# Eight-core decoder block: each 1 MB weight piece fetched as 256 rows of 4 KB in place of 128 rows of 8 KB

## The chip, the cores and the metric

The kernel runs on all eight NeuronCores of one Trainium2 chip. Each core has its own TensorE (PE), VectorE (DVE), ScalarE (ACT), GpSimd (POOL) and SyncE (SP), its own on-chip memory of 128 partitions, and 16 DMA engines that bring data from the chip's main memory (HBM). The cores do not talk to each other. The metric is the device time of the slowest core in microseconds (us), as the median of several runs.

## The reference, cut to what matters

The input is 256 tokens of 2048 float32 features. One decoder layer is computed: a wide projection `w_in`, two token mixers side by side (sparse attention, and a Mamba-2 state-space scan), a gated merge, an output projection, and then an expert layer in which every token picks 16 of 16384 experts for each of 8 heads.

```python
h = rmsnorm(x, attn_norm[l])
proj = h @ w_in[l]
q, kv, nsa_g, z, xbc, dt, merge_g = split_columns(proj, IN_SIZES)
o_nsa = native_sparse_attention(q, kv, nsa_g, ...)
o_ssm = mamba2_mixer(z, xbc, dt, ...)
g = jax.nn.sigmoid(merge_g.reshape(B, S, 2, D) + gate_bias[l])
merged = g[:, :, 0] * (o_nsa @ w_branch_nsa[l]) + g[:, :, 1] * (o_ssm @ w_branch_ssm[l])
x = x + merged @ w_out[l]
x = x + peer_ffn(rmsnorm(x, ffn_norm[l]), peer_w_q[l], peer_sub_keys[l], peer_u[l], peer_v[l])
...
ue = u[eb]                                             # rows of 2048 floats, chosen by token
act = gelu(einsum('btd,bthkd->bthk', hb, ue))
out = einsum('bthk,bthkd->btd', gb * act, v[eb])
```

All weights are float32. Every core reads every weight of the projections (about 180 MB), and its own tokens' rows of the expert tables `u` and `v` (64 gathers of 128 rows of 8 KB).

## The kernel before, in words

Each core owns 32 of the 256 tokens. Keys, values and the state-space inputs are needed for all tokens up to its own, and each core computes these for itself; all other products are computed for its own 32 tokens alone.

**The stream.** All weights come in one list, `STREAM`, of 181 pieces: a first small one of 128 rows of 5 KB (`small`), and 180 pieces of 1 MB, each stored in HBM as 128 rows of 8 KB, one row for each partition. SP walks the list in one loop (lines 320 to 324) and puts piece n into slot n mod 9 of `ring`, a ring of nine slots of 8 KB per partition. From the tenth piece on SP first waits until the piece that held the slot has been used (`piece_used`), and each landed piece raises the semaphore `landed` of its slot by 16. The order of the list is fixed by `stream_order`.

**The users of a piece.** The order on PE is the order of the list. There are two sorts of pieces:

- 44 heavy ones (`cmpk`, `cmpv`, `slck`, `wink`, `v`, `b`, `x`), whose products are taken over all 256 tokens at more than one rounding of float32: ACT writes a rounded copy (line 778), DVE the rest (line 1037), and PE multiplies three times, in 48 matmuls of 128x256 at line 356 for a feature tile, and 24 of 128x512 at line 373 for a `v` piece.
- 136 others. Most of them are for the core's own 32 tokens: PE takes the piece straight from the ring, with 8 matmuls of 128x512 at line 397 in most cases (`q`, `z`, `mg0`, `mg1`, `bn`, `bs`, `wo`, `wqa`, `wqb`).

In the first two thirds of the list a heavy piece is followed by one or two of the others. The last 16 `bs`, 16 `wo`, 8 `wqa` and 8 `wqb` pieces have nothing heavy between them.

**The experts.** When the stream is through, the same ring takes the rows of `peer_u` and `peer_v`: POOL issues 64 gathers (line 766), DVE forms a dot product for each `u` gather (line 1423) and PE adds up the `v` rows (line 735).

**Other loads.** The tokens `x` come first on SP's queue, as four transfers of 128 rows of 4 KB (line 319; in HBM the rows are 16 KB apart, and each transfer takes a quarter of each). ACT issues four loads of constants, whose rows are 0.5 KB to 2.2 KB long. POOL issues some small ones.

Of the kernel before, what the change touches and what calls it, by code (L numbers as in the profile page):

```python
# [29 lines left out]
P = 128  # L30
CORES = 8
D = 2048
KT = D // P
# [25 lines left out]
EXPERTS = PASSES * TOPK  # L59

PIECE = 2048
SLOTS = 9
SMALL = SH + 3 * HEADS

# [51 lines left out]
def shape_constants():  # L116
    r = np.arange(P)
    keep = np.zeros((P, C_END), np.float32)
    keep[:, C_IDENT:C_IDENT + P] = np.eye(P)
    keep[:, C_ONES:C_ONES + P] = 1  # L120
    keep[:, C_TRI:C_TRI + P] = r[:, None] <= r[None, :]
    keep[:, C_SAME:C_SAME + P] = r[:, None] % OWN == r[None, :] % OWN
    keep[:, C_IOTA:C_IOTA + 16] = np.arange(16)[None, :]
    t = np.arange(OWN)
    keep[:, C_EYE:C_EYE + OWN] = r[:, None] + (ST - 1) * P == OWN_AT + t[None, :]
    return keep


def core_tables(core):

    pad = S - OWN * (core + 1)
    table = np.zeros((P, T_END), np.float32)
    place, t = np.arange(S), np.arange(P) % OWN
    seen = (place[None, :] >= pad) & (place[None, :] <= OWN_AT + t[:, None])
    table[:, T_MASK:T_MASK + S] = np.where(seen, 0, NEG)
    block = np.arange(NC) * CS - pad
    ok = (block[None, :] >= 0) & (block[None, :] + CB - 1 <= OWN_AT - pad + t[:, None])
    table[:, T_CB:T_CB + NC] = np.where(ok, 0, NEG)
    table[:, T_C01:T_C01 + NC] = ok
    r = np.arange(P)  # L140
    for st in range(ST):
        at = r[:, None] + st * P
        table[:, T_TRI + st * OWN:T_TRI + (st + 1) * OWN] = (at >= pad) & (at <= OWN_AT + np.arange(OWN)[None, :])
    half = ROPE // 2
    inv = np.float32(THETA) ** (-np.arange(half, dtype=np.float32) / np.float32(half))
    ang = np.maximum(place - pad, 0).astype(np.float32)[None, :] * inv.astype(np.float32)[:, None]
    key_table = np.concatenate([np.tile(np.cos(ang), (2, 1)), np.concatenate([-np.sin(ang), np.sin(ang)])], axis=1)
    own = ang[:, OWN_AT:].T
    table[:, T_QCOS:T_QCOS + half] = np.tile(np.cos(own), (J, 1))
    table[:, T_QSIN:T_QSIN + half] = np.tile(np.sin(own), (J, 1))  # L150
    return table, key_table.astype(np.float32)
# [26 lines left out]
def build(nc, a):  # L178
    with ExitStack() as ctx:
        def sb(name, n, dt=F32, stack=ctx):  # L180
            return stack.enter_context(nc.sbuf_tensor(name + "_sb", [P, n], dt))

        def sem(name):
            return ctx.enter_context(nc.semaphore(name))
# [3 lines left out]
        with ExitStack() as as_rounded:  # L188
            ring_lo = sb("ring_lo", SLOTS * PIECE, F32R, as_rounded)
            h_hi = sb("h_hi", KT * S, F32R, as_rounded)  # L190
        ring = sb("ring", SLOTS * PIECE)
        late = sb("late", KT * S)
        w_hi = sb("w_hi", 2 * PIECE, F32R)
        h_lo = sb("h_lo", KT * S, F32R)
# [38 lines left out]

        def slot_ap(n, width=PIECE):
            at = (n % SLOTS) * PIECE
            return ring[:, at:at + width]
# [23 lines left out]

        landed = [sem(f"landed{k}") for k in range(SLOTS)]
        gathered = [sem(f"gathered{k}") for k in range(SLOTS)]
        piece_used = sem("piece_used")
# [6 lines left out]
        def ev(name):  # L270

            if name not in E:
                E[name] = sem(name)
            return E[name]
# [9 lines left out]
        def lo_ap(n):  # L284
            at = (n % SLOTS) * PIECE
            return ring_lo[:, at:at + PIECE]
# [29 lines left out]
        @block.sync  # L316
        def _(sp):
            for c in range(4):
                sp.dma_start(tok[:, c * 1024:(c + 1) * 1024], a["x_T"][:, c * 1024:(c + 1) * 1024]).then_inc(x_in[c], 16)
            for n, (kind, i) in enumerate(STREAM):  # L320
                if n >= SLOTS:
                    sp.wait_ge(piece_used, n - SLOTS + 1)
                width = KT * SMALL if kind == "small" else PIECE
                sp.dma_start(slot_ap(n, width), a[kind][i]).then_inc(landed[n % SLOTS], 16)
            sp.wait_ge(ev("out_ready"), 1)
            sp.dma_start(a["out"], h2_row).then_inc(ev("stored"), 16)
            sp.wait_ge(ev("stored"), 16)
# [1128 lines left out]
def feature_tiles(w):  # L1456

    return w.reshape(KT, P, -1, P).transpose(2, 1, 0, 3).reshape(-1, P, KT * P)


def row_tiles(w, per):

    return w.reshape(KT // per, per, P, -1).transpose(0, 2, 1, 3).reshape(KT // per, P, -1)


def own_layout(x):

    return x.reshape(OWN, J, COLS).transpose(1, 0, 2).reshape(P, COLS)


def columns(x):
    return x.reshape(-1, P).T


def spread(x):
    return np.broadcast_to(x, (P, x.shape[-1]))


def lay_out(x, attn_norm, w_in, gate_bias, nsa_cmp_pos, nsa_cmp_w1, nsa_cmp_b1, nsa_cmp_w2, ssm_conv_w, ssm_conv_b,
            ssm_dt_bias, ssm_a_log, ssm_d, ssm_norm, w_branch_nsa, w_branch_ssm, w_out, ffn_norm, peer_w_q,  # L1480
            peer_sub_keys, peer_u, peer_v, final_norm):

    at = np.cumsum([0, HEADS * HD, 6 * GROUPS * HD, 3 * HEADS, D, (X_T + 2 * B_T) * P, SH, 2 * D])
    q, kv, gates, z, xbc, dt, merge = (w_in[0][:, at[n]:at[n + 1]] for n in range(7))
    branch = lambda b, c: kv[:, (b * 2 + c) * GROUPS * HD:(b * 2 + c + 1) * GROUPS * HD]
    gates = gates.reshape(D, GROUPS, R, 3).transpose(0, 2, 1, 3).reshape(D, 3 * HEADS)
    cw = ssm_conv_w[0].reshape(CONV, X_T + 2 * B_T, P)
    par = np.concatenate([
        columns(attn_norm[0]), cw.transpose(2, 1, 0).reshape(P, -1), columns(ssm_conv_b[0]), nsa_cmp_b1[0].T,
        nsa_cmp_pos[0].transpose(2, 0, 1).reshape(P, 2 * CB), spread(ssm_dt_bias[0]), spread(ssm_a_log[0]),  # L1490
        spread(ssm_d[0]), nsa_cmp_w2[0].transpose(1, 0, 2).reshape(P, 2 * P)], axis=1)
    assert par.shape[1] == V_END
    shared = {
        "small": row_tiles(np.concatenate([dt, gates], axis=1), KT),
        "cmpk": feature_tiles(branch(0, 0)), "cmpv": feature_tiles(branch(0, 1)),
        "slck": feature_tiles(branch(1, 0)), "wink": feature_tiles(branch(2, 0)),
        "v": np.concatenate([row_tiles(branch(b, 1), 4) for b in (1, 2)]),
        "w1": nsa_cmp_w1[0].reshape(2, 4, 8, P, P).transpose(1, 3, 2, 0, 4).reshape(4, P, PIECE),
        "x": feature_tiles(xbc[:, 0:X_T * P]), "b": feature_tiles(xbc[:, X_T * P:(X_T + B_T) * P]),
        "c": row_tiles(xbc[:, (X_T + B_T) * P:], 4),  # L1500
        "q": row_tiles(q, 1), "z": row_tiles(z, 1), "mg0": row_tiles(merge[:, 0:D], 1), "mg1": row_tiles(merge[:, D:], 1),
        "bn": row_tiles(w_branch_nsa[0], 1), "bs": row_tiles(w_branch_ssm[0], 1), "wo": row_tiles(w_out[0], 1),
        "wqa": row_tiles(peer_w_q[0][:, 0:D // 2], 2), "wqb": row_tiles(peer_w_q[0][:, D // 2:], 2),
        "peer_u": peer_u[0], "peer_v": peer_v[0],
        "sub_keys": peer_sub_keys[0].transpose(3, 0, 1, 2).reshape(P, 2 * PH * NKEY),
        "const": shape_constants(), "par": par,
        "blocks": (np.arange(J)[:, None] == np.arange(P)[None, :] // OWN).astype(np.float32),
        "row_par": np.concatenate([p.reshape(J, COLS) for p in (gate_bias[0, 0], gate_bias[0, 1], ssm_norm[0], ffn_norm[0],
                                                                final_norm)], axis=1),
    }  # L1510
    shared = {("w_" + n if n in AT_KINDS else n): np.ascontiguousarray(w) for n, w in shared.items()}
    each = []
    for core in range(CORES):
        table, key_table = core_tables(core)
        own = x[0][core * OWN:(core + 1) * OWN]
        seen = np.concatenate([np.zeros((OWN_AT - core * OWN, D), np.float32), x[0][:(core + 1) * OWN]])
        each.append({"x": np.ascontiguousarray(seen.T.reshape(KT, P, S).transpose(1, 0, 2).reshape(P, KT * S)),
                     "own_x": np.ascontiguousarray(own_layout(own)), "table": table,
                     "key_table": key_table})
    return shared, each  # L1520


AT_KINDS = {kind for kind, _ in STREAM}
# [17 lines left out]
```

## Time and profile before

| | |
|---|---|
| median of 3 runs | 813.93 us (812.67 to 814.02) |
| span of the profiled execution, slowest core (6) | 812.1 us |
| spans of the eight cores | 797.1 to 812.1 us |
| PE busy | 567.8 us (70%) |
| DVE, ACT, POOL busy | 331.7, 171.7, 78.9 us |
| moved by DMA | 261.67 MB, mean 322 GB/s |
| chain that ended last | DMA 51%, PE 34%, DVE 8% |

The span is the time from the first to the last instruction of core 6. Of the profiled execution no other time than this span is shown; the three timed runs lie 0.6 to 1.9 us above it, and all sums below are made against the span.

The profile's DMA row gives the mean busy share of the 16 DMA engines in each of 40 slices, and the GB/s row what they moved. A share near 1 with a steady rate says that the queue of transfers was never empty. The chain that ended last is followed back from the last instruction: where it names a DMA, everything behind it waited for that transfer to land; where it names PE, PE had all its data and was the one that others waited for.

### The profile page before, as it was taken

To read this page: it belongs to the slowest core of one execution; us is meant where nothing else is said; L and a number is where in the kernel's file an instruction comes from. 1 tells how busy PE (TensorE), PEld (TensorE's weight loads), DVE (VectorE), ACT (ScalarE), POOL (GpSimd) and SP (SyncE) were. 2 spreads that over 40 slices of the span, in tenths; PEclk is the share of its full clock that TensorE was granted. 3 is DMA by queue.
4 is the path that set the end of the run, shared out by engine and by line. 5 is a ranking of instruction groups with operands and counts; after the bars stand their busy time and mean duration, and the time that the engine had idled before them with its cause. 6 is when DMAs were issued, how large, how long until landed. Compare 5 with 4: busy or idle time off the path is not lost.

```text
span 812.1 us, 9439 instructions; the slowest of 8 cores (797.1 to 812.1 us)
## 1 busy us (share of the span) xinstructions
PE 567.8 (70%) x4069; PEld 345.4 (43%) x4069; DVE 331.7 (41%) x506; ACT 171.7 (21%) x233; POOL 78.9 (10%) x78
## 2 busy tenths in 40 slices
PE   2699988988789999999999756656543333222333
PEld 0577766875456877878888210002210000000000
DVE  5922753432453554564554100001237533434333
ACT  3522221333222653222531200000102000000001
POOL 1200000000000000000000000000033623322310
PEclk9999998999988888888999785655655555555555
DMA  8999999999999999999999999999999999999994
GB/s 247 333 328 337 338 331 339 336 340 337 335 336 332 339 335 305 284 293 329 316 294 293 311 335 335 335 333 339 337 336 337 333 333 342 335 322 341 335 333 161
DMA packets 36873, 261.67 MB, mean 322 GB/s; under 512 B 4208, under 2 KB 4340, under 8 KB 5472
## 3 DMA queue, kind: packets, MB, share of 16 engines
q1 hardware_dynamic: 26784, 191.77, 72.2%
q0 software_dynamic: 9568, 68.47, 25.0%
q10 hardware_dynamic: 480, 0.83, 0.4%
q8 instruction: 32, 0.52, 0.3%
q14 instruction: 9, 0.07, 0.0%
HBM read 260.79 MB, written 0.26 MB: 321 GB/s over the span
## 4 chain that ended last, share of the span: by engine, by line
DMA 51%; PE 34%; DVE 8%; ACT 3%; issue 2%; POOL 1%; DVEq 0%; SPq 0%; POOLq 0%
PE bank L356 19%; DMA ring_sb<-peer_u,expert_sb 11%; DMA ring_sb<-peer_v,expert_sb 10%; PE bank L397 7%; DMA ring_sb<-w_wo 6%; DMA ring_sb<-w_v 5%; DMA ring_sb<-w_wink 5%; DMA ring_sb<-w_wqa 3%; PE bank L373 3%; DMA ring_sb<-w_slck 2%; DMA ring_sb<-w_b 2%; DMA ring_sb<-w_bs 2%; ACT w_hi_sb L778 2%; DMA ring_sb<-w_cmpv 2%; POOL ring_sb L766 1%
## 5 line engine op out<-in xcount | busy, mean ns | idle before, releaser
L1037 DVE TENSOR_TENSOR ring_lo_sb<-ring_sb,w_hi_sb 128x2048 fp32r<-128x2048 f32 x44 | 100.7, 2289 | 142.8 <-ACT w_hi_sb L778 142.6
L735 PE MATMUL bank<-ring_sb,pick_sb 128*32 128x512 f32 x256 | 61.9, 1060 | 130.0 <-DMA ring_sb<-peer_v,expert_sb 114.1
L778 ACT ACTIVATE w_hi_sb<-ring_sb 128x2048 fp32r<-128x2048 f32 x44 | 84.1, 1910 | 241.2 <-PE bank L356 82.9
L1423 DVE CUSTOM_DVE_ANT_0 ring_sb<-ring_sb,kT_sb 128x2048 f32<-128x2048 f32 x32 | 73.4, 2292 | 114.2 <-DMA ring_sb<-peer_u,expert_sb 114.2
L397 PE MATMUL bank<-ring_sb,late_sb 128*32 128x512 f32 (+1 forms) x512 | 77.5, 738 | 50.6 <-DMA ring_sb<-w_wo 18.3
L356 PEld LDWEIGHTS bank<-h_hi_sb,w_hi_sb 128*128 128x128 f32 x576 | 74.3, 201 | 39.5 <-issue 37.4
L356 PE MATMUL bank<-h_hi_sb,w_hi_sb 128*128 128x256 f32 x576 | 81.6, 297 | 8.7 <-ACT w_hi_sb L778 8.7
L735 PEld LDWEIGHTS bank<-ring_sb,pick_sb 128*32 128x32 f32 x256 | 6.7, 140 | 185.0 <-DMA ring_sb<-peer_v,expert_sb 168.9
L356 PE MATMUL bank<-h_hi_sb,ring_lo_sb 128*128 128x256 f32 x576 | 77.3, 289 | 0.3 <-DVE ring_lo_sb L1037 0.3
L356 PE MATMUL bank<-h_lo_sb,w_hi_sb 128*128 128x256 f32 x576 | 77.4, 289 | 0.0
L356 PEld LDWEIGHTS bank<-h_hi_sb,ring_lo_sb 128*128 128x128 f32 x576 | 74.0, 200 | 0.5 <-DVE ring_lo_sb L1037 0.5
L356 PEld LDWEIGHTS bank<-h_lo_sb,w_hi_sb 128*128 128x128 f32 x576 | 74.2, 201 | 0.0
L397 PE MATMUL bank<-ring_sb,h_end_sb 128*32 128x512 f32 x512 | 68.5, 655 | 0.0
L397 PEld LDWEIGHTS bank<-ring_sb,late_sb 128*32 128x32 f32 x512 | 16.4, 142 | 108.0 <-DMA ring_sb<-w_wo 40.6
L766 POOL DMA_INDIRECT ring_sb<-peer_u,expert_sb x32 | 36.3, 1136 | 192.3 <-DVE expert_sb L1409 145.4
L983 ACT ACTIVATE act_row_sb<-dot_sb 128x1 f32<-128x1 f32 x32 | 6.4, 202 | 170.2 <-DVE dot_sb L1423 170.2
L753 POOL DMA_DIRECT2D late_sb<-row_par x1 | 0.5, 518 | 411.3 <-PE bank L356 411.3
L766 POOL DMA_INDIRECT ring_sb<-peer_v,expert_sb x32 | 33.1, 1034 | 70.7 <-DVE dot_sb L1423 60.6
L1220 DVE TENSOR_SCALAR conv_buf_sb<-bank,par_sb 128x256 f32<-128x256 f32 x20 | 10.9, 543 | 65.1 <-PE bank L356 65.1
L1222 DVE SCALAR_TENSOR_TENSOR conv_buf_sb<-bank,par_sb,conv_buf_sb 128x255 f32<-128x255 f32 (+2 forms) x60 | 28.9, 482 | 2.1
L397 PEld LDWEIGHTS bank<-ring_sb,h_end_sb 128*32 128x32 f32 x512 | 14.4, 114 | 29.2 <-issue 27.2
L373 PE MATMUL bank<-w_hi_sb,h_hi_sb 128*128 128x512 f32 x64 | 18.0, 427 | 9.0 <-ACT w_hi_sb L778 7.1
(242 smaller groups left out, 472.8 us busy)
## 6 DMA issues: line engine op xcount, KB each, us to landing
ring_sb<-w_mg SPq DMA_DIRECT2D x32, 1024.0 KB, 21.6
ring_sb<-w_q SPq DMA_DIRECT2D x16, 1024.0 KB, 17.4
ring_sb<-w_z SPq DMA_DIRECT2D x16, 1024.0 KB, 21.9
ring_sb<-w_x SPq DMA_DIRECT2D x16, 1024.0 KB, 9.9
ring_sb<-w_bn SPq DMA_DIRECT2D x16, 1024.0 KB, 8.7
ring_sb<-w_bs SPq DMA_DIRECT2D x16, 1024.0 KB, 15.6
ring_sb<-w_wo SPq DMA_DIRECT2D x16, 1024.0 KB, 26.2
ring_sb<-w_v SPq DMA_DIRECT2D x8, 1024.0 KB, 20.6
```

What stands on the lines that cost most here:

```text
L356: mm = pe.matmul(bank[o % 2][:, 0:S], w[:, k * P:(k + 1) * P], x[:, k * S:(k + 1) * S], start=(part == 0 and k == 0), stop=(part == 2 and ...
L373: mm = pe.matmul(bank[st][:, :], x[:, kt * S + st * P:kt * S + (st + 1) * P], w[:, k * 512:(k + 1) * 512], start=(quarter == 0 and part == ...
L397: mm = pe.matmul(b[j * OWN:(j + 1) * OWN, 0:cols], lhs(kt), w[:, at:at + cols], start=(kt == 0), stop=(kt == KT - 1 and kind not in bias_r ...
L735: mm = pe.matmul(bank[0][j * OWN:(j + 1) * OWN, :], pick[:, (e % 4) * OWN:(e % 4 + 1) * OWN], slot_ap(n)[:, j * COLS:(j + 1) * COLS], star ...
L753: pool.dma_start(norm_rows, a["row_par"][:, 2 * COLS:]).then_inc(ev("norms_in"), 16)
L766: pool.indirect_dma_start(slot_ap(n), None, a["peer_" + kind], bass.IndirectOffsetOnAxis(ap=expert[:, e:e + 1], axis=0))\
L778: return act.activation(out, x, ACT.Copy)
L983: act.activation(act_row[:, e:e + 1], dot[:, e:e + 1], ACT.Gelu).then_inc(ev("acted"), 1)
L1037: v.tensor_tensor(lo_ap(n), slot_ap(n), hi_of(m).bitcast(F32), ALU.subtract).then_inc(lo_ready, 1)
L1220: st(v.tensor_scalar(out, u[:, 0:S], w(CONV - 1), par[:, V_CBI + tile:V_CBI + tile + 1], ALU.mult, ALU.add))
L1222: ins = v.scalar_tensor_tensor(out[:, back:S], u[:, 0:S - back], w(CONV - 1 - back), out[:, back:S], ALU.mult, ALU.add)
L1423: v.tensor_tensor_reduce(out=slot_ap(n), in0=slot_ap(n), in1=h_rep, scale=1.0, scalar=0.0, op0=ALU.mult, op1=ALU.add, accum_out=dot[:, e:e ...
```

## The change: how a weight piece lies in HBM, and the shape of its transfer

On the host the function `halves` lays each 1 MB piece out as two blocks. The first holds the first 4 KB of each of the 128 rows one after the other, the second the last 4 KB. In the kernel the transfer's destination is the same 8 KB per partition, seen as two halves of 1024 floats, and its source is the two blocks with the partition put first. So each transfer names 256 runs of 4 KB where it named 128 of 8 KB. The small first piece, `x`, the constants and the gathers are as they were.

```diff
+HALVES = 2
...
             for n, (kind, i) in enumerate(STREAM):
                 if n >= SLOTS:
                     sp.wait_ge(piece_used, n - SLOTS + 1)
-                width = KT * SMALL if kind == "small" else PIECE
-                sp.dma_start(slot_ap(n, width), a[kind][i]).then_inc(landed[n % SLOTS], 16)
+                if kind == "small":
+                    sp.dma_start(slot_ap(n, KT * SMALL), a[kind][i]).then_inc(landed[n % SLOTS], 16)
+                else:
+                    sp.dma_start(slot_ap(n).rearrange("p (h c) -> p h c", h=HALVES),
+                                 a[kind][i].rearrange("h p c -> p h c")).then_inc(landed[n % SLOTS], 16)
...
+def halves(w):
+
+    return w.reshape(-1, P, HALVES, PIECE // HALVES).transpose(0, 2, 1, 3)
...
+    shared = {n: halves(w) if n in AT_KINDS and n != "small" else w for n, w in shared.items()}
```

No instruction is added, dropped or moved on any engine. On SP's queue the transfers stand in the same places with another shape. Before, at the start of the program (`w_` names are the weights by kind):

```order
L319 DMA tok_sb<-x 128x1024 x4
L324 DMA ring_sb<-w_small 128x1280
L324 DMA ring_sb<-w_cmpk 128x2048
L324 DMA ring_sb<-w_q 128x2048 x2
L324 DMA ring_sb<-w_cmpk 128x2048
```

And with the change, at the same place:

```order
L320 DMA tok_sb<-x 128x1024 x4
L325 DMA ring_sb<-w_small 128x1280
L327 DMA ring_sb<-w_cmpk 128x2x1024
L327 DMA ring_sb<-w_q 128x2x1024 x2
L327 DMA ring_sb<-w_cmpk 128x2x1024
```

Only the shape (128x2x1024 for 128x2048) and the line numbers differ.

## Rows read from the trace of the kernel before

**Rows 1.** The page: spans, DMA share and rate in 40 slices of 20.3 us.

```profile
span 812.1 us, 9439 instructions; the slowest of 8 cores (797.1 to 812.1 us)
...
DMA  8999999999999999999999999999999999999994
GB/s 247 333 328 337 338 331 339 336 340 337 335 336 332 339 335 305 284 293 329 316 294 293 311 335 335 335 333 339 337 336 337 333 333 342 335 322 341 335 333 161
```

**Rows 2.** Chain of waits, core 6: start us, us, what; four pieces of it.

```profile
220.85 20.15 DMA ring_sb<-w_v
...
261.55 17.85 DMA ring_sb<-w_b
...
324.38 6.62 PE bank L356 x48
...
417.97 5.96 PE bank L356 x48
424.14 0.99 PE bank L397 x8
425.14 5.94 PE bank L356 x48
...
475.81 16.40 DMA ring_sb<-w_bs
...
551.07 26.73 DMA ring_sb<-w_wqa
577.84 1.98 PE bank L397 x16
```

**Rows 3.** Stretches, core 6: window, us, busy us by engine, PE clock, DMA share, GB/s.

```profile
340.00:360.00 20.00, 20.00 (x148) 16.01 (x147) 11.38 (x15) 5.20 (x6) 0.00 (x0) 0.81 0.98 295
...
420.00:440.00 20.00, 20.00 (x164) 16.98 (x163) 11.07 (x15) 5.21 (x6) 0.00 (x0) 1.00 1.00 297
440.00:460.00 20.00, 17.03 (x98) 8.71 (x100) 2.38 (x5) 4.78 (x10) 1.61 (x3) 0.83 0.99 296
460.00:480.00 20.00, 14.95 (x220) 5.29 (x216) 3.77 (x11) 1.12 (x3) 0.00 (x0) 0.83 1.00 334
...
640.00:700.00 60.00, 17.41 (x72) 1.84 (x72) 25.16 (x30) 2.03 (x10) 22.10 (x22) 0.50 1.00 338
```

**Rows 4.** Longer stretches: core 0, then core 6, same columns.

```profile
60.00:280.00 220.00, 193.84 (x1417) 145.97 (x1416) 96.03 (x132) 63.68 (x74) 0.00 (x0) 0.97 1.00 337
...
60.00:280.00 220.00, 199.93 (x1427) 148.46 (x1426) 96.09 (x132) 64.77 (x75) 0.00 (x0) 0.93 1.00 336
...
460.00:580.00 120.00, 72.95 (x554) 16.89 (x546) 8.25 (x23) 4.75 (x11) 0.00 (x0) 0.63 1.00 336
```

**Rows 5.** The page: DMA queue, packets, MB, share of 16 engines' span.

```profile
q1 hardware_dynamic: 26784, 191.77, 72.2%
q0 software_dynamic: 9568, 68.47, 25.0%
q10 hardware_dynamic: 480, 0.83, 0.4%
```

**Rows 6.** Short stretches at the start, core 6, columns as in rows 3.

```profile
4.00:6.00 2.00, 0.00 (x0) 0.00 (x0) 0.00 (x0) 0.00 (x0) 0.00 (x0) 1.00 0.88 235
6.00:8.00 2.00, 0.00 (x0) 0.00 (x0) 0.00 (x0) 0.42 (x1) 0.00 (x0) 1.00 1.00 192
8.00:10.00 2.00, 0.00 (x0) 0.00 (x0) 1.33 (x1) 0.64 (x1) 0.00 (x0) 1.00 0.85 227
...
24.00:28.00 4.00, 1.11 (x25) 0.79 (x29) 3.86 (x7) 1.14 (x2) 1.19 (x1) 1.00 1.02 347
```

**Rows 7.** DMA issues of SP: min/median/max ns of the instruction, first and last start.

```profile
L324 SPq DMA_DIRECT2D ring_sb<-w_mg x32: 327/328/797, 165.1 to 346.0; - x32
L324 SPq DMA_DIRECT2D ring_sb<-w_cmpk x4: 327/708/1446, 3.9 to 40.3; - x4
```

**Rows 8.** Waits of SP's queue: us in total, times, longest.

```profile
SPq L324 <- PE bank L356: 218.8, 36, 7.6
SPq L324 <- PE bank L397: 190.3, 118, 10.2
```

## The prediction

> **What bounds the kernel now.** I read the page's DMA rows first. In 40 slices the engines' share is 9 tenths or more in all but the first and the last, and the rate is 331 to 342 GB/s in most, but 284 to 329 in eight slices from the sixteenth to the twenty-third [rows 1]. So there are two regimes, and the chain of waits puts bounds on them. Up to the `w_b` piece that lands at 261.55 + 17.85 = 279.4 us the chain is mostly transfers of some 20 us with one or two products of PE between them; then it is PE alone, a 48-matmul tile of 6.6 us (5.96 later) after the other with no transfer in it; from 475.8 us it is transfers again, to 551.07 + 26.73 = 577.8 us, where the stream is used up [rows 2]. Behind that come the gathers, which this change does not touch.
>
> In the stretches by time the first regime reads 336 to 337 GB/s at a DMA share of 1.00, the same on core 0 and core 6, and the last part of the stream, 460 to 580 us, again 336 at 1.00 [rows 4]. At 640 to 700 us POOL's gathers, whose rows of 8 KB lie anywhere in a table, run at 338 [rows 3]. Two sorts of transfer, in contiguous pieces and scattered, issued by two engines, end at the same rate. That looks like a limit on bytes, and not on where the rows lie or who names them. In the PE-bound stretch PE is busy 20.00 of 20 us and the rate is 295 to 297 GB/s [rows 3]. That is what PE asks for: one heavy and one other piece, 2 x 1.049 MB, in 5.96 + 0.99 us and the gaps, 7.17 us from one tile to the next (417.97 to 425.14) [rows 2], or 293 GB/s.
>
> **The change, part by part.** It doubles the runs of 180 transfers: 180 x 128 = 23,040 packets of 8 KB become 46,080 of 4 KB. The queue of SP had 26,784 packets [rows 5], so 49,824 are to be expected. Bytes, order, waits and slots are the same.
>
> *How much of the span hangs on the stream's rate.* The weights flow from about 10 us (before that `x` and constants) to 279.4 us: 269 us. The second regime starts at about 460 us, where the rate is back at 334 from 296 [rows 3], and lasts to 577.8: 118 us. Together 387 us. If the stream's rate changes by 1%, the span changes by 3.9 us. The 180 us between them belong to PE: there the stream may lose (336 - 293) / 336 = 13% before PE waits.
>
> *What a packet costs beside its bytes.* While the engines are busy all the time at 336 GB/s, a packet of 8 KB takes 8192 x 16 / 336 = 390 ns of its engine [rows 4]. How much of this goes with the packet and how much with the bytes, the queues' totals tell only roughly. SP's queue took 0.722 x 16 x 812.1 = 9381 us for 26,784 packets and 191.77 MB; ACT's queue of constants 0.004 x 16 x 812.1 = 52 us for 480 packets and 0.83 MB [rows 5]. Two equations, time = a x packets + b x bytes, give a = 31 ns and b = 44.6 ns for a KB of 1000 bytes. The share of 0.4% is rounded; with 0.35 or 0.45% a is 14 or 49 ns. The gathers' queue is a third point: 3249 us for 9568 packets and 68.47 MB, where the two constants say 297 + 3054 = 3351. They miss it by 3%, so an a of this size is no more than an estimate.
>
> *What this means for the sum.* One more packet for each 8 KB at 31 ns would be 31 / 390 = 8% of the rate, 387 x 0.08 = 31 us. At 14 ns it is 3.6%, 14 us. These hold if the engine's own time is what limits. If the limit is on bytes behind the engine, as the equal rates of stream and gathers say [rows 3, 4], the engine waits a little less for its data and the sum is 0. I take 0, because those two rows are measured over 120 and 220 us at full load, while the constants' queue is 52 us of engine time at the start.
>
> *The nearest rows with 4 KB* are those of `x`. From 4 to 10 us they and the constants are nearly all that moves, and the engines do 235, 192 and 227 GB/s at shares of 0.88, 1.00 and 0.85, so 267, 192 and 267 for a full share, 242 in the mean [rows 6]. Taken over as it stands, it would be 336 / 242 = 1.39 times the stream's time: the 387 us would cost 151 more, and the stretch of PE would be bound by DMA too. This is the far bound. I don't take it as a price: the rows of `x` lie 16 KB apart with three quarters skipped, the constants among them have rows of 0.5 to 2.2 KB, and all of it is the start of a program. On the other side the best stretch is 24 to 28 us with 347 GB/s [rows 6], 3.2% above 336: the far bound for a gain, 387 x 0.032 = 12 us.
>
> *The issue on SP.* A transfer's instruction takes 0.33 us in the median, up to 1.45 us among the first [rows 7]. Should it take twice as long for twice the runs, SP would be 180 x 0.33 = 59 us longer at it, out of the 409 us that it waits for PE in two rows [rows 8]; a piece comes every 3.12 us. The cost is 0, hidden by those waits. At the start the four `x` transfers are ahead in the queue and keep the engines busy. The cover would be gone only if an issue took over 3.1 us.
>
> *PE, ACT, DVE.* They read the same bytes at the same addresses on chip, so nothing changes for them, except through when a piece lands.
>
> Sum: 812.1 + 0 = 812.1 us of span. The three timed runs lie 0.6 to 1.9 us above the span, so I expect a median near that of before, 813.9 us.
>
> **Rivals.**
>
> *A. Faster: halves let the memory deliver more.* If the limit at 336 GB/s is not on bytes alone but on how requests of long rows collide in the memory, then an engine that goes from one 4 KB run to another 512 KB further on may find its data sooner. What speaks for it: rates above 336 do occur, 347 over 4 us, with packets of the same sort as later [rows 6], and rates of 339 to 342 over single slices [rows 1]. Against it: scattered rows of the gathers did not change the rate. Price: from 336 to 347, 12 us; 812.1 - 12 = 800, some 802 us as a median. The Trainium skill has a measurement that bears on this (DMA: Bandwidth & Descriptors, in the section on the iDMA fabric): with both cores of a memory pair reading, each in transfers of 1 MiB with rows of 4 KiB, the two together got about 702 GB/s, 351 each. By that figure, as an estimate, the stream would gain 4.3% and the kernel some 16 us, and end near 798 us. The trace of before has no stretch that long at such a rate, and no 4 KB rows at full load, so it can't say.
>
> *B. Slower: a packet has its price.* Mechanism: each DMA engine spends a fixed time for each packet before the next one's bytes flow, and this is not hidden under the wait for memory. It decides if the engine is idle for no part of its 390 ns; the place is the two DMA-bound regimes, and in PE's stretch it costs nothing up to 13%. For it: the two-queue estimate [rows 5] and the low rates of `x` [rows 6]. Against it: the same rate in both sorts of transfer. Price: 14 to 31 ns for each additional packet; I take the lower end, since the third queue doesn't fit, 812.1 + 14 = 826, some 828 us as a median. A part of it, with the rest hidden, gives anything from 814 up. The same page of the Trainium skill (section on why small descriptors are slow) speaks of a fixed handful of cycles for each packet and calls it a matter of packets of 256 bytes; by it the price at 4 KB would be near the bottom of this range. No run yet shows it.
>
> *C. The transfers are not 256 packets.* If the write side keeps its 8 KB and the read side is joined, or the shape is rewritten, then the packets stay at 26,784 and nothing changes: 813.9 us. The shape on SP's queue speaks against it. It ends where my forecast does.
>
> **Chances.** No change by the limit on bytes: 0.34. C: 0.03. A, with any part of its gain that can be told: 0.31. B, with any part of its price: 0.32. A measurement of this kernel can tell a change from none from about 0.2%, 1.6 us, up; that is 0.4% of the stream's rate, so small parts of A or B already count. This gives faster 0.31, same 0.37, slower 0.32. The likeliest case alone spans 812.3 to 815.5 us. The range has to reach to both sides: down to 799 (all of A and a little of what the page's figure adds), up to 829 (B at 14 ns). Beyond it lie the 31 ns and the rows of `x`.
>
> **What would show it.** In the profile of the changed kernel SP's queue should read 49,824 packets with 191.77 MB; 26,784 means C. The stretches 60 to 280 and 460 to 580 us should read 336 GB/s at a share of 1.00: 340 or more is A, 332 or less is B. The PE-bound stretch should stay as it is, with tiles of 5.96 us, and the gathers at 338. In the chain the `w_b` transfer should land near 279 us and the last of the stream near 578. The issue of a piece on SP may read 0.33 or 0.66 us without effect. I am wrong if the DMA-bound stretches show another rate with the same bytes, or if PE's stretch gets waits for pieces in it, which would need a loss of over 13%.

## The result, and the profile after

The first comparison has six runs of each kernel. The kernel before took 814.45 us in the median (812.67 to 815.86), the changed one 823.18 us (804.35 to 826.25). The medians say 1.1% slower. The ratio given with them says 1.2% faster: it is 0.9881, with a 95% interval of 0.9855 to 0.9908. It leaves out the runs in which a whole die had a lower granted clock, and so sets only two runs of the changed kernel (804.35 and 805.64) against the kernel before. In those two all cores had a mean clock of 0.784 to 0.800. The profiled run of the kernel before has two cores at 0.76, and these two are its slowest. The other four runs of the changed kernel, with two to six cores below 0.77, took 822.57 to 826.25 us. Which of these the change made, and which the clock, the first comparison can't tell. The experiments below can: like for like the change costs 1.2 to 1.3%, some 10 us. That is clear of the noise, and small.

The page of the changed kernel, its first lines and the rows of its queues:

```profile
span 803.8 us, 9439 instructions; the slowest of 8 cores (796.7 to 803.8 us)
...
DMA  8999999999999999999998999999999999999995
GB/s 267 331 332 333 330 325 337 330 333 332 332 336 328 328 337 303 326 332 336 330 317 290 320 336 324 342 335 330 331 331 342 346 334 317 343 347 340 340 331 189
DMA packets 59913, 261.67 MB, mean 326 GB/s; under 512 B 4208, under 2 KB 4340, under 8 KB 51552
...
q1 hardware_dynamic: 49824, 191.77, 72.0%
q0 software_dynamic: 9568, 68.47, 25.0%
```

SP's queue has the 49,824 packets that were forecast, with the same bytes as before [rows 5]. The second to the tenth slice read 325 to 337 GB/s, where the kernel before has 328 to 340 [rows 1].

The stretches of core 0 (window, us, busy us of PE, PEld, DVE, ACT and POOL, PE clock, DMA share, GB/s):

```profile
60.00:280.00 220.00, 196.72 (x1430) 148.81 (x1429) 95.62 (x132) 62.58 (x73) 0.00 (x0) 0.96 1.00 331
...
460.00:580.00 120.00, 74.92 (x456) 16.42 (x456) 9.42 (x38) 6.31 (x12) 0.00 (x0) 0.60 1.00 334
```

At the same share of 1.00 the stream moves 331 GB/s where it moved 336 to 337 [rows 4]. So the engines are as busy and carry less. And yet the span of this core, 803.8 us, is no longer than what core 0 had before:

```profile
core 0: 805.0 us, clock 0.787
```

Why that is no contradiction comes with the first experiment.

Two groups of SP's issues on core 0 (min/median/max ns of the instruction, first and last start), and four rows of its chain of waits (start and length in us):

```profile
L327 SPq DMA_DIRECT2D ring_sb<-w_mg x32: 367/1256/5697, 167.7 to 344.0; - x32
L327 SPq DMA_DIRECT2D ring_sb<-w_wo x16: 543/2756/7712, 473.6 to 523.2; - x16
...
549.25 22.62 DMA ring_sb<-w_wqa
571.91 1.98 PE bank L401 x16
573.97 33.99 DMA ring_sb<-w_wqb
608.00 1.98 PE bank L401 x16
```

An issue of these two kinds now takes 1.3 and 2.8 us in the median, and up to 7.7 us, where an issue took 0.33 us [rows 7]. Others (`w_q`, `w_x`, `w_bn`, `w_bs`) stay at 0.37 us in the median. The chain runs through a `w_wqb` piece that needs 33.99 us to land. Before, no piece among the rows shown took over 26.73 us and the last one was a `w_wqa` [rows 2].

### The profile page after: what moved, and what is told of

It reads as the page before. It is cut to its first block, busy times and chain, and to the rows that moved or that the text cites. A ratio compares the mean times of both kernels' runs of the same rounds, so it can differ in the third digit from the quotient of the medians.

```text
span 803.8 us, 9439 instructions; the slowest of 8 cores (796.7 to 803.8 us)
## 1 busy us (share of the span) xinstructions
PE 555.2 (69%) x4069; PEld 338.4 (42%) x4069; DVE 331.2 (41%) x506; ACT 171.6 (21%) x233; POOL 75.5 (9%) x78
## 3 DMA queue, kind: packets, MB, share of 16 engines
q1 hardware_dynamic: 49824, 191.77, 72.0%
## 4 chain that ended last, share of the span: by engine, by line
DMA 52%; PE 34%; DVE 8%; ACT 3%; issue 2%; POOL 0%; SPq 0%; DVEq 0%; POOLq 0%
PE bank L360 18%; DMA ring_sb<-peer_v,expert_sb 9%; DMA ring_sb<-peer_u,expert_sb 9%; PE bank L401 7%; DMA ring_sb<-w_wo 6%; DMA ring_sb<-w_v 5%; DMA ring_sb<-w_wink 5%; DMA ring_sb<-w_wqb 4%; PE bank L377 3%; DMA ring_sb<-w_bs 3%; DMA ring_sb<-w_wqa 3%; DMA ring_sb<-w_b 3%; DMA ring_sb<-w_slck 2%; ACT w_hi_sb L782 2%; DMA ring_sb<-w_cmpv 2%
## 5 line engine op out<-in xcount | busy, mean ns | idle before, releaser
L360 PE MATMUL bank<-h_hi_sb,ring_lo_sb 128*128 128x256 f32 x576 | 75.0, 283 | 0.6 <-DVE ring_lo_sb L1041 0.6
L360 PEld LDWEIGHTS bank<-h_hi_sb,ring_lo_sb 128*128 128x128 f32 x576 | 71.7, 192 | 0.8 <-DVE ring_lo_sb L1041 0.8
L401 PE MATMUL bank<-ring_sb,h_end_sb 128*32 128x512 f32 x512 | 61.7, 598 | 0.0
L770 POOL DMA_INDIRECT ring_sb<-peer_u,expert_sb x32 | 33.8, 1057 | 194.3 <-DVE expert_sb L1413 145.5
L377 PE MATMUL bank<-w_hi_sb,h_hi_sb 128*128 128x512 f32 x64 | 19.9, 462 | 9.8 <-ACT w_hi_sb L782 7.2
```

The source lines that it names most:

```text
L360: mm = pe.matmul(bank[o % 2][:, 0:S], w[:, k * P:(k + 1) * P], x[:, k * S:(k + 1) * S], start=(part == 0 and k == 0), stop=(part == 2 and ...
L377: mm = pe.matmul(bank[st][:, :], x[:, kt * S + st * P:kt * S + (st + 1) * P], w[:, k * 512:(k + 1) * 512], start=(quarter == 0 and part == ...
L401: mm = pe.matmul(b[j * OWN:(j + 1) * OWN, 0:cols], lhs(kt), w[:, at:at + cols], start=(kt == 0), stop=(kt == KT - 1 and kind not in bias_r ...
L770: pool.indirect_dma_start(slot_ap(n), None, a["peer_" + kind], bass.IndirectOffsetOnAxis(ap=expert[:, e:e + 1], axis=0))\
```

## The experiments

Theories. **P**: each packet costs its engine a fixed time beside its bytes, also at full load. **L**: not their number but the second block, 512 KB away, costs. **F** and **N** are the two readings of the first ratio: the change is 1.2% faster; or the difference is one of clocks.

**The kernel before, against itself, and the changed kernel again.** No edit. Both on one chip, in turn with the kernel before.

> The kernel before itself, timed against itself, to learn which spread a comparison has here. Theory N (the 1.2% of the first result comes from which cores ran at the lower TensorE clock, not from the rows): this one too shows differences of up to 1.2% between runs, and cores at a mean clock of 0.78 or more have spans of 796 to 805 us, those at 0.76 some 811 to 824 us. Theory F (4 KB rows make the kernel 1.2% faster): this one stays at 812 to 816 us in all undisturbed runs, ratio 1.000.

> The changed kernel again, on the same chip as the run before it. Theory N: cores at a mean clock of 0.78 or more have spans of 796 to 805 us as in the kernel before, so the ratio to it is within 0.2% where clocks are alike; the stretch of 60 to 280 us moves 331 to 333 GB/s where the kernel before has 336 to 337. Theory F: ratio 0.988, with cores of the same clock 9 us shorter.

Measured: the kernel before against itself 813.88 us, ratio 0.9999 (0.9982 to 1.0017). The changed kernel 824.15 us (822.97 to 825.29) against 813.73, ratio 1.0124 (1.0109 to 1.0139). Here both profiles have a pair of cores at about 0.76 that ends last. The cores of the kernel before (span, mean granted clock):

```profile
core 0: 791.0 us, clock 0.782
core 1: 793.2 us, clock 0.783
...
core 4: 809.1 us, clock 0.760
core 5: 812.4 us, clock 0.757
```

and of the changed kernel:

```profile
core 0: 800.2 us, clock 0.792
core 1: 803.2 us, clock 0.787
core 2: 818.9 us, clock 0.762
core 3: 821.7 us, clock 0.757
core 4: 803.8 us, clock 0.741
```

Read in pairs of like clock: 791.0 and 793.2 became 800.2 and 803.2; 809.1 and 812.4 became 818.9 and 821.7. That is 9 to 10 us each time. Such a pair is 18 to 19 us longer than the pair of cores 0 and 1 in the same execution, in both kernels. Core 4 has the lowest mean clock of all and yet 803.8 us. What decides is in which stretch the clock is low. The changed kernel's core 2 and core 4 in their slow stretches:

```profile
320.00:380.00 60.00, 60.00 (x433) 46.63 (x433) 34.44 (x51) 16.23 (x19) 0.00 (x0) 0.81 0.96 299
...
60.00:280.00 220.00, 216.24 (x1429) 159.47 (x1423) 94.98 (x129) 65.38 (x75) 0.00 (x0) 0.81 1.00 332
```

Core 2 has 0.81 where PE sets the pace, core 4 where the stream does, and there the rate stays at 332.

So theory F falls. N's expectation held for the spans of the changed kernel and for its rate. It failed for the ratio, where it had 0.2%, and for the kernel before, whose six runs lie within 811.88 and 814.67 us and whose cores at the higher clock need 787.3 to 793.2 us, some 10 less than in the profile of the first comparison. The rate shows where that comes from. Core 0 of the kernel before, here:

```profile
60.00:280.00 220.00, 198.06 (x1438) 149.15 (x1437) 97.58 (x133) 66.22 (x77) 0.00 (x0) 0.96 1.00 339
...
460.00:570.00 110.00, 71.03 (x444) 15.82 (x440) 9.63 (x37) 5.51 (x10) 0.00 (x0) 0.57 1.00 341
```

and core 0 of the changed kernel:

```profile
60.00:280.00 220.00, 195.33 (x1430) 146.61 (x1429) 95.48 (x132) 63.14 (x74) 0.00 (x0) 0.97 1.00 332
...
460.00:570.00 110.00, 68.56 (x406) 13.91 (x406) 4.71 (x13) 4.42 (x9) 0.00 (x0) 0.60 1.01 334
```

With rows of 8 KB all eight cores of this execution move 339 to 340 GB/s from 60 to 280 us, where the first profile had 336 to 337 [rows 4]; with 4 KB it is 331 to 333 in both. The kernel before was first profiled in an execution with a rate 1% lower than in this one. Why that one was lower is not shown; a comparison of two profiles of different executions hid some 40% of the loss (336 to 332 GB/s, where 339 to 332 is like for like).

**A third comparison**, on another chip. No edit.

> The changed kernel a third time, to have it beside the kernel before where the TensorE clock of all cores may be alike. Theory P (each packet costs 8.4 ns of its engine beside its bytes: 387 us at 390 ns per 8 KB is 2.2% or 8 us, 10 us measured last time): cores at a mean clock of 0.78 or more need 797 to 804 us against 787 to 795 for the kernel before, cores at 0.76 some 819 to 826 us against 809 to 816; ratio 1.012 where the clocks are alike. Theory F (4 KB rows are 1.2% faster, as the first comparison had it): ratio 0.988.

Measured: 805.83 us (804.28 to 810.09) against 796.05, ratio 1.0134 (1.0111 to 1.0157). In this profile no core is under 0.789, and the spans are 797.6 to 805.0 us. The 804 to 806 us of the first comparison's two short runs are thus the changed kernel's usual time at the higher clock, and the kernel before has 796 us there. This chip is another one than that of the first experiment, and the change costs the same on both.

**Shorter rows in the whole kernel.**

```diff
-HALVES = 2
+HALVES = 4        # rows of 2 KB; and 8 for rows of 1 KB
```

> Each piece as four blocks of 128 rows of 2 KB, 512 packets. If a packet costs a fixed time beside its bytes (theory P), the loss of rate from 8 KB to 4 KB (336 to 331-333 GB/s, 1.2% in 60 to 280 us, 5 ns per 8 KB) grows threefold, to some 3.6% or 324 GB/s, and the span by 387 us x 3.6% = 14 us less what PE's stretch takes back, so 5 to 14 us. If the loss comes from the second block and not from the packets' number (theory L), the rate stays at 330 to 333 GB/s and the time as with 4 KB.

> Each piece as eight blocks of 128 rows of 1 KB, 1024 packets. Theory P: seven times the loss of 4 KB, 8 to 9% or about 308 GB/s in the DMA-bound stretches, span plus 20 to 33 us. Theory L: rate 330 GB/s and no more time than with 4 KB.

Measured: 2 KB 849.64 us (836.08 to 851.57) against 813.73. In the 836.08 us run all cores are at 0.779 to 0.785; in the others, as in the kernel before on this chip, some pairs are at 0.76 or less. The profiled run's cores at 0.773 and more have 826.2 to 833.0 us. 1 KB 885.87 us, ratio 1.0892 (1.0876 to 1.0907). Core 0 with 2 KB:

```profile
60.00:280.00 220.00, 187.43 (x1329) 141.01 (x1328) 89.06 (x117) 56.80 (x60) 0.00 (x0) 0.95 1.00 317
```

and with 1 KB:

```profile
60.00:280.00 220.00, 172.87 (x1225) 130.69 (x1224) 81.56 (x109) 49.74 (x49) 0.00 (x0) 0.94 1.03 293
...
320.00:380.00 60.00, 60.00 (x473) 48.46 (x472) 31.66 (x55) 23.03 (x30) 0.00 (x0) 0.97 1.02 296
```

The rates fall from row length to row length: 339, 332, 317, 293 GB/s. L is out in the form it was given (it had 330 for both). P's direction holds, but its losses were too small (it had 324 and 308 GB/s), since they were scaled from the first pair of profiles. The times rose by 36 and 72 us, against 5 to 14 and 20 to 33 expected. With 1 KB the engines are full in 320 to 380 us too, at 296 GB/s and a share of 1.02, where core 0 of the kernel before moves 336. The same two transfers whose landings the last part follows from 8 to 4 KB, with 2 KB on core 0:

```profile
277.76 17.83 DMA ring_sb<-w_b
...
575.85 17.35 DMA ring_sb<-w_wqa
```

They land at 295.6 and 593.2 us.

**The stream by itself.** Everything but the weight pieces is left out: no products, no gathers, output zeros. SP issues the 180 pieces three times over and waits only for the slot's last landing. The last of the four stores the two halves of a row next to each other, each followed by 64 unused floats. The first hunk is against the kernel before, the other two are the last kernel against the 4 KB stream.

```diff
-                if n >= SLOTS:
-                    sp.wait_ge(piece_used, n - SLOTS + 1)
+                if n >= SLOTS:
+                    sp.wait_ge(landed[n % SLOTS], 16 * (n // SLOTS))
...
-                                 a[kind][i].rearrange("h p c -> p h c")).then_inc(landed[n % SLOTS], 16)
+                                 a[kind][i][:, :, 0:PIECE // HALVES]).then_inc(landed[n % SLOTS], 16)
...
-    return w.reshape(-1, P, HALVES, PIECE // HALVES).transpose(0, 2, 1, 3)
+    w = w.reshape(-1, P, HALVES, PIECE // HALVES)
+    return np.pad(w, ((0, 0), (0, 0), (0, 0), (0, 64)))
```

> Only the stream: the 180 pieces of 1 MB, three times over (566 MB), into the ring with nine in flight, no product, no gather and no other load, output zeros; rows of 8 KB. If the memory behind the engines sets the rate, 336 GB/s, so 566.2 MB / 336 = 1685 us and both halves of it alike. If something of the whole kernel slows it (compute on chip, other queues), it is faster, up to 350 GB/s or 1618 us.

> The same stream alone with two blocks of 128 rows of 4 KB for each piece. Theory P or L: 1.2% below the rate of the 8 KB stream, about 332 GB/s or 1706 us. If the limit is on bytes alone and the lower rate in the whole kernel came from its clock or its waits: the same time as with 8 KB to 0.3%. By the figure of the Trainium skill (DMA: Bandwidth & Descriptors, the section on the iDMA fabric), 351 GB/s, 1613 us.

> The same stream alone with four blocks of 128 rows of 2 KB. Theory P: three times the loss of 4 KB, about 324 GB/s or 1747 us. Theory L: as with 4 KB.

> The same stream alone in runs of 4 KB, 256 for each piece, but stored in the old order: the two halves of a partition's row stand next to each other, each followed by 256 unused bytes, so that they stay two packets. Theory P: the same rate as with two blocks of 4 KB. Theory L (the distance of 512 KB between the halves costs): the rate of the 8 KB rows.

The pages, 8 KB first:

```profile
span 1670.8 us, 575 instructions; the slowest of 8 cores (1666.9 to 1670.8 us)
q1 hardware_dynamic: 77904, 566.53, 99.0%
```

4 KB:

```profile
span 1707.0 us, 575 instructions; the slowest of 8 cores (1703.7 to 1707.0 us)
q1 hardware_dynamic: 147024, 566.53, 99.2%
```

2 KB:

```profile
span 1779.0 us, 575 instructions; the slowest of 8 cores (1773.9 to 1779.0 us)
q1 hardware_dynamic: 285264, 566.53, 99.8%
```

4 KB, the halves side by side:

```profile
span 1707.4 us, 575 instructions; the slowest of 8 cores (1704.3 to 1707.4 us)
q1 hardware_dynamic: 147024, 566.53, 99.2%
```

This is the price of a packet with nothing else in the way. From 8 to 4 KB there are 69,120 more packets, 4,320 for each of 16 engines, and 36.2 us more: 8.4 ns each. From 4 to 2 KB there are 8,640 more for each engine and 72.0 us: 8.3 ns each. There are two executions of each stream, 0.8 to 2.5 us apart, so the prices are good to some 0.6 and 0.3 ns. The two agree, although the rate changed in between, so nothing of it is hidden at full load. The whole kernel bears it out: 3 x 8.4 and 7 x 8.4 ns more for every 8 KB, on the 387 ns that 8 KB take at 339 GB/s, give 318 and 294 GB/s, and core 0 moved 317 and 293. With the halves side by side it is 1707.4 for 1707.0 us: the distance costs nothing, the number does. L is out for good. The clock plays no part here, as PE does nothing. Whether the 8.4 ns pass in the engine itself or in a memory that serves shorter requests less well, these runs don't tell apart; they show that the engines are busy for them.

P as I had put it before these runs was again too small, since 1.2% had been put in: 1.2% was expected and 2.2% came, and at 2 KB 1747 us were expected and 1779 came. The Trainium skill's 351 GB/s for both cores of a pair with rows of 4 KiB (DMA: Bandwidth & Descriptors, the section on the iDMA fabric) was not met by any of the eight cores: all read 334 or 335 in 60 to 1660 us.

**Longer rows.** Two pieces that follow each other come as one transfer with rows of 16 KB. This needs an even number of slots, so a third kernel prices a ring of eight.

```diff
-SLOTS = 9
+SLOTS = 8
...
-            for n, (kind, i) in enumerate(STREAM):
+            for n in range(1, N_STREAM, 2):
+                if n + 1 >= SLOTS:
+                    sp.wait_ge(piece_used, n + 1 - SLOTS + 1)
+                sp.dma_start(slot_ap(n, 2 * PIECE), a["pairs"][n // 2]).then_inc(pair_landed(n)[0], 16)
```

> The other direction: two pieces that follow each other in the list lie side by side for each partition and come as one transfer of 128 rows of 16 KB into two neighbouring slots; 90 transfers of 2 MB, a ring of 8 slots in place of 9. Theory P: half as many packets as with 8 KB, 4.2 ns less for each 8 KB, so the DMA-bound stretches move 1.1% more (344 GB/s where 8 KB rows have 340) and the kernel gains 4 us, 0.5%, less what the smaller ring and the later landing of a pair's first piece cost. If rows over 8 KB are cut again or cost more (theory L8), the rate stays at that of 8 KB and the kernel is slower by the ring's cost.

> The kernel before with a ring of 8 slots in place of 9, rows of 8 KB, to price the smaller ring of the run with pairs. Both theories: 0 to 3 us slower than the kernel before, with the same rate of 340 GB/s in 60 to 280 us.

> The stream alone, three times over, as 270 transfers of 128 rows of 16 KB with eight slots (four transfers) in flight, output zeros. Theory P: 34,560 packets fewer than with 8 KB, 2,160 for each engine, x 8.4 ns = 18 us less than the 1671 us of that stream, so 1653 us or 343 GB/s over the span. Theory L8: 1671 us or more.

Measured: the pairs 803.46 us, ratio 1.0106 (1.0090 to 1.0123); the ring of eight with single pieces 800.37 us, ratio 1.0059 (1.0045 to 1.0073), 4.3 us more than the 796.05 of before, where 0 to 3 were expected. The stream alone, rows of 16 KB:

```profile
span 1669.7 us, 302 instructions; the slowest of 8 cores (1661.9 to 1669.7 us)
q1 hardware_dynamic: 39024, 566.51, 99.4%
```

Half the packets, and 1.1 us less where P had 18. So P's price does not go on above 8 KB: 2,160 packets fewer for each engine brought 0.5 ns each (on the fastest core 5.0 us, 2.3 ns each). This stream ran on another chip than the other four, which could hide a part. The whole kernels ran on one chip. Core 0 with a ring of eight, single pieces first, then pairs:

```profile
60.00:280.00 220.00, 196.07 (x1447) 147.26 (x1446) 96.00 (x132) 65.52 (x75) 0.00 (x0) 0.98 1.00 340
460.00:570.00 110.00, 69.53 (x398) 13.50 (x390) 4.47 (x12) 3.56 (x8) 0.00 (x0) 0.58 1.00 338
...
60.00:280.00 220.00, 200.24 (x1418) 152.00 (x1418) 95.91 (x132) 64.93 (x74) 0.00 (x0) 0.92 1.00 338
460.00:570.00 110.00, 58.75 (x366) 14.39 (x370) 4.47 (x12) 3.46 (x7) 0.00 (x0) 0.72 1.00 345
```

Over all cores the rate from 60 to 280 us is 340 to 341 GB/s with 8 KB and 338 to 343 with 16 KB, no gain; from 460 to 570 us it is 338 to 342 and 343 to 345. So in the second stretch P's 344 did come, for a reason that is not shown, and the time shows nothing of it: the pairs are 3 us slower than the single pieces in the same ring. No version ran faster than the kernel before.

## Why the prediction was right or wrong

**The range held, the likeliest case did not.** I gave 813.9 us with a range of 799 to 829; all three comparisons have medians in it. The third, 805.83 us, is there for another reason than the ones I gave: it lies below my 813.9 because the kernel before takes 796.05 us on that chip. And "no change" was wrong, and the sign of the first ratio would have been a wrong reason to be content with rival A. What happened is rival B, at 0.32.

**Packets, bytes, order.** Right: 49,824 packets, the same 191.77 MB, the same places in the queue. Rival C is out.

**The part of the span that hangs on the rate.** Borne out from 8 to 4 KB only: 387 us, 3.9 us for each per cent. With 8.4 ns on a packet time of 390 ns, 2.2%, this gives 8.3 us. The chain of core 0 shows it between like executions. The kernel before:

```profile
256.31 20.22 DMA ring_sb<-w_b
...
534.32 24.98 DMA ring_sb<-w_wqa
```

and the changed kernel:

```profile
263.26 18.38 DMA ring_sb<-w_b
...
543.82 23.77 DMA ring_sb<-w_wqa
...
569.79 33.79 DMA ring_sb<-w_wqb
```

The `w_b` transfer lands at 276.5 and at 281.6 us, 5.1 later, the `w_wqa` one at 559.3 and at 567.6, 8.3 later; the span is 9.2 us longer. With rows of 2 KB the sum no longer holds. The price gives 6.5% there, 25 us. Core 0's `w_b` lands 19.1 us later than in the kernel before, near the 17 that 269 us give, but its `w_wqa` 33.9 us later and its end (833.0 us) comes 42.0 us later. Between the two landings 14.8 us more pass, where the second regime's 118 us give 7.7.

One reading was wrong besides: the `w_wqa` piece that lands at 577.8 us is not where the stream is used up. Eight `w_wqb` pieces follow it. In the second pair of profiles the last of them lands on core 0 at 588.6 us in the kernel before (issued at 557.7) and at 603.6 us in the changed one.

**The price of a packet, taken as 0.** This is the step that failed. I read one rate for two sorts of transfer, contiguous and scattered, as a limit on bytes behind the engines, under which an engine's own time would vanish. Both had rows of 8 KB. Their agreement says that the place of the rows doesn't matter, which the halves side by side confirmed; it says nothing on their length. The measured 8.4 ns add in full, and the term that I put at 0 is 8.3 us. My two-queue estimate of 14 to 49 ns was too high, its lower end being nearest (with a share of 0.35% the rows give 13 rather than 14 ns). It had been priced at 14 us, and the change cost 10.4 us on one chip (824.15 against 813.73) and 9.8 on the other (805.83 against 796.05).

**The rows of `x` as a bound.** Right not to take them as a price: 4 KB rows at full load read 332 GB/s, and not 242.

**The stretch of PE.** The cover of 13% was read too wide. The 293 GB/s that PE asks for came from the stretch's last tiles, from 418 us on, and the 295 at 340 to 360 us from core 6 at a clock of 0.81 [rows 3]. On a core at full clock 320 to 380 us is no stretch of PE alone: in the second pair of profiles core 0 of the kernel before moves 336 GB/s there with a DMA share of 0.99 and the changed one 334 at 1.01, with PE busy all the time, so both engines are at their limit. With rows of 2 KB it is 314 GB/s with PE still busy for 60.00 of 60 us. That PE does not wait there does not make the loss free: the 7 us that the sum lacks between the two landings at 2 KB are the sign of it. I take it that the ring gets less far ahead of PE in this stretch and the rest is paid for behind it; that was not measured apart.

**The issue on SP.** I expected 0.33 or 0.66 us without effect. It is up to 7.7 us. I take it that the queue takes in no more rows until some are done; no run tests it. It comes out of the time in which SP had waited for PE: in the second comparison core 0's two largest waits for it fall from 214.6 and 176.8 us to 168.8 and 173.9 us. Of core 0's chain 0.6 us are such issues of weight pieces (0.51 and 0.13 us), where it was none before. So its cost is next to nothing here, and its size was misjudged. With 2 KB more of them stand in the chain, up to 3.55 us each.

**What I had not seen at all: the end of the stream.** The last pieces share the engines with the first gathers. Between the first gather's first packet and the stream's last one, core 0 of the kernel before moved some 150 packets of the stream and 200 of the gathers, 1.2 and 1.6 MB, in 8.4 us; with the change it was some 345 and 460 packets, 1.4 and 3.8 MB, in 16.0 us. That both ratios are 0.75 is chance, as other cores have 0.43 to 0.82. The shares are told better by the first microseconds, when both queues still have work: from 2 to 6 us after the first gather's first packet core 0 starts 85 packets of the stream and 85 of the gathers with rows of 8 KB, and 96 and 100 with rows of 4 KB. With 1 KB it is 633 and 557 from 4 to 20 us, and about the same on all eight cores. (Where some engines are through with their part of the stream, the gathers get more: 61 and 110 on core 6 with 8 KB.) So the engines take turns by packet, and a stream with packets of half the length gets half the bytes. The Trainium skill has this rule (DMA: Bandwidth & Descriptors, the section on queues, rings and completion order: each engine goes round its queues packet by packet), and the trace agrees, with one row as one packet.

The last `w_wqb` piece takes 33.8 us to land in place of 30.9, lands 15.0 us later (588.6 and 603.6 us), and stands in the chain, which before went past it from a `w_wqa` piece straight to the gathers. How much of the span this is can be told only roughly, by what is left of the longer span behind the landing of the last `w_wqa`: 0.9 us on core 0, 0.8, 1.6 and 2.8 us on cores 1, 6 and 7. With rows of 2 KB it is 8 us on core 0.

## What to carry to other kernels

The length of a transfer's contiguous rows is a cost of its own even where the DMA share is 1.00 on all cores: here 8.4 ns for each packet and engine, 2.2% of a DMA-bound stretch from 8 to 4 KB, and next to no time gained from 8 to 16 KB. A stretch in which the compute engine is never idle need not be free cover for a slower stream: at 2 KB it wasn't. Two transfers with one rate show no limit on bytes unless they differ in the thing that is to be changed. And a ratio needs the cores' clocks beside it: a lower clock in the stretch that PE bounds cost 18 to 19 us here, nearly twice what the change did, and turned the sign of the first ratio.

## What the runs showed of the hardware that I had not expected

- A fixed time of 8.3 to 8.4 ns per packet, from 8 to 4 and from 4 to 2 KB alike, at a DMA share of 0.99 to 1.01 on all eight cores; from 16 to 8 KB 0.5 to 2.3 ns, on two chips.
- Where two queues have work, the DMA engines share by packet and not by bytes: on core 0 85 packets to 85 with rows of 8 KB in the stream, 96 to 100 with 4 KB and 633 to 557 with 1 KB, against gathers with rows of 8 KB.
- SP's issue of one transfer of 256 rows takes 0.37 to 7.9 us at full load, one of 128 rows 0.33 us in the median.
- The same kernel moved 336 to 337 GB/s in one execution and 339 to 340 in another, from 60 to 280 us on all cores at a share of 1.00.
- A pair of cores at 0.81 of the clock where PE sets the pace has a span 18 to 19 us longer; a pair at 0.81 from 60 to 280 us, where the stream does, has 799.8 and 803.8 us, as its neighbours at full clock.
